# mLSTM keys and values: units of two heads and 512 columns instead of one head and 256 columns

## The edit

Two mLSTM heads lie in two neighbouring places of the ring, 2 and 3, and a unit is 128 tokens by the 512 columns of both: 24 units of 24 matmuls where there were 48. A pair of heads has its two places for two phases, and its eight units stand two by two between the small units, so that all other slots go through places 0 and 1. The output slots take fixed places; four of them lie where the tokens were. ScalarE copies a unit with three instructions (two for the keys, one for the values), TensorE adds both heads to a state of 258 columns, and the mLSTM work on the own rows (`m_turn`, `m_pairs`, `m_out` and what follows) of head h comes one phase later; that of heads 4 and 5 both comes in the last stage, beside the output projection, where that of head 5 alone was.

```diff
 PHASE = [
-    [(GK, 1), GZ[0], MZ[0], (MK, 0), MQ[0], MO[0]],
-    [(GK, 2), GZ[1], (GQ, 1), (MK, 1)],
-    [(GK, 3), MZ[1], (MK, 2), MQ[1], MO[1]],
-    [(GK, 4), (GQ, 2), (MK, 3), XZ[0], MQ[2]],
-    [(GK, 5), GZ[2], MZ[2], (MK, 4), MO[2]],
-    [XZ[1], (MK, 5)],
+    [(GK, 1), GZ[0], (MK, 0), (MK, 1), MZ[0], (MK, 2), (MK, 3), MQ[0]],
+    [(GK, 2), (GQ, 1), (MK, 4), (MK, 5), GZ[1], MO[0], (MK, 6), (MK, 7)],
+    [(GK, 3), MZ[1], (MK, 8), (MK, 9), MQ[1], (MK, 10), (MK, 11), XZ[0]],
+    [(GK, 4), (GQ, 2), (MK, 12), (MK, 13), MO[1], XZ[1], (MK, 14), (MK, 15)],
+    [(GK, 5), GZ[2], (MK, 16), (MK, 17), MZ[2], (MK, 18), (MK, 19), MQ[2]],
+    [MO[2], (MK, 20), (MK, 21), (MK, 22), (MK, 23)],
 ]
...
+SLOTS_AT = [(s, i % RING) for i, s in enumerate(BEFORE)] + [
+    ((GK, 1), 1), ((MK, 0), 2), ((MK, 1), 3), (GZ[0], 0), (MZ[0], 1), (MQ[0], 0), ((GK, 2), 1),
...
+SLOTS_AT += [((WOUT, i), at) for i, at in enumerate((RING, 0, RING + 1, 1, RING + 2, 2, 3, RING + 3))]
...
+def free_after(slot):
+
+    if place_of(slot) >= RING:
+        return unit_of(MK, MH // 2 - 1, 2 * (place_of(slot) - RING) + 1) + 1
+    past = [s for s in range(slot) if place_of(s) == place_of(slot)]
+    return last_unit(past[-1]) if past else 0
...
-                    fed = 7 * n + max(part - 1, 0)
+                    fed = 2 * (7 * n + max(part - 1, 0))
                     if fed:
                         act.wait_ge(S["m_fed"], fed)
-                    act.activation(kend[:, part % 2, :], ps[:, bank, 0:P], ACT.Copy, scale=wend[:, n, part:part + 1])
-                    act.activation(vx[:, part % 2, 0:P], ps[:, bank, P:2 * P], ACT.Copy, scale=rstd_tiles[:, part:part + 1])\
+                    both = ps[:, bank, :].rearrange("p (a n) -> p a n", a=2)
+                    for a in range(2):
+                        act.activation(kend[:, part % 2, a, :], both[:, a, 0:P], ACT.Copy, scale=wend[:, 2 * n + a, part:part + 1])
+                    act.activation(vx[:, part % 2, :, 0:P], both[:, :, P:2 * P], ACT.Copy, scale=rstd_tiles[:, part:part + 1])\
                         .then_inc(S["unit_out"], 1)
...
                 if h == GH - 1:
                     advance(ALL_UNITS)
                     split_hi(LATE)
+                    m_first(MH - 2, ALL_UNITS)
+                    turned_hi(2)
                     z_gate(h)
                     split_hi(LATE + 1)
-                    turned_hi(2)
+                    m_carried(MH - 2)
+                    m_first(MH - 1, ALL_UNITS)
                     split_hi(LATE + 2)
+                    m_square(MH - 2)
+                    m_carried(MH - 1)
                     split_hi(LATE + 3)
-                    m_first(h, ALL_UNITS)
+                    m_square(MH - 1)
                     turned_hi(3)
-                    m_carried(h)
-                    m_square(h)
...
-                pe.matmul(ps[:, 7, 0:P + 1], kend[:, part % 2, :], vx[:, part % 2, :], start=(part == 0),
-                          stop=(part == OWN - 1)).then_inc(S["m_fed"], 1)
+                for a in range(2):
+                    pe.matmul(ps[:, 7, a * (P + 1):(a + 1) * (P + 1)], kend[:, part % 2, a, :], vx[:, part % 2, a, :],
+                              start=(part == 0 and a == 0), stop=(part == OWN - 1 and a == 1), skip_group_check=True)\
+                        .then_inc(S["m_fed"], 1)
...
+                    elif kind == MK:
+                        k, term = divmod(j, TERMS)
+                        mm = pe.matmul(ps[:, bank, :].rearrange("p (a n) -> p a n", a=2),
+                                       (xn_hi, xn_hi, xn_lo)[term][:, k, part * P:(part + 1) * P],
+                                       (w_hi, w_lo, w_hi)[term][:, PAIR, k, :], start=(j == 0), stop=(j == UNIT - 1))
...
                 if c == 0:
+                    m_turn(MH - 2)
                     turn(2)
+                if c == 1:
+                    m_pairs(MH - 2)
                 if c == 2:
+                    m_out(MH - 2)
                     m_turn(MH - 1)
-                    turn(3)
                 if c == 3:
                     m_pairs(MH - 1)
                 if c == 4:
                     m_out(MH - 1)
+                if c == 6:
+                    pe.wait_ge(S["m_hs"], MH)
+                    turn(3)
```

More of the change, by code:

```diff
@@ L92 @@
 PHASE = [
-    [(GK, 1), GZ[0], MZ[0], (MK, 0), MQ[0], MO[0]],
-    [(GK, 2), GZ[1], (GQ, 1), (MK, 1)],
-    [(GK, 3), MZ[1], (MK, 2), MQ[1], MO[1]],
-    [(GK, 4), (GQ, 2), (MK, 3), XZ[0], MQ[2]],
-    [(GK, 5), GZ[2], MZ[2], (MK, 4), MO[2]],
-    [XZ[1], (MK, 5)],
-]
-SLOTS = BEFORE + [s for p in PHASE for s in p]
-FIRST_OUT = len(SLOTS)
+    [(GK, 1), GZ[0], (MK, 0), (MK, 1), MZ[0], (MK, 2), (MK, 3), MQ[0]],
[4 more added lines that the diff above has]
+    [MO[2], (MK, 20), (MK, 21), (MK, 22), (MK, 23)],
+]
+SLOTS_AT = [(s, i % RING) for i, s in enumerate(BEFORE)] + [
+    ((GK, 1), 1), ((MK, 0), 2), ((MK, 1), 3), (GZ[0], 0), (MZ[0], 1), (MQ[0], 0), ((GK, 2), 1),
+    ((GQ, 1), 0), (GZ[1], 1), (MO[0], 0), ((GK, 3), 1), (MZ[1], 0), ((MK, 2), 2), ((MK, 3), 3),
+    (MQ[1], 1), (XZ[0], 0), ((GK, 4), 1),
+    ((GQ, 2), 0), (MO[1], 1), (XZ[1], 0), ((GK, 5), 1), (GZ[2], 0), ((MK, 4), 2), ((MK, 5), 3),
+    (MZ[2], 1), (MQ[2], 0), (MO[2], 1),
+]
+FIRST_OUT = len(SLOTS_AT)
 GROUPS = D_MODEL // WCOLS
@@ L104 @@
 LATE = FIRST_OUT + GROUPS
-ROOM = {FIRST_OUT + 3: 0, FIRST_OUT + 4: 1, FIRST_OUT + 5: 2, FIRST_OUT + 7: 3}
+SLOTS_AT += [((WOUT, i), at) for i, at in enumerate((RING, 0, RING + 1, 1, RING + 2, 2, 3, RING + 3))]
+SLOTS = [s for s, _ in SLOTS_AT]
+ROOMS = 4
+PAIR = slice(2, 4)
 def place_of(slot):
-    return RING + ROOM[slot] if slot in ROOM else (FIRST_OUT - 1 if slot == FIRST_OUT + 6 else slot) % RING
-SLOTS += [(WOUT, GROUPS * r + i) for r in range(2) for i in range(GROUPS)]
-MIXED = list(range(GH, GH + 4)) + list(range(GH + MH, GH + MH + XH)) + list(range(GH - 1)) + [GH + 4, GH + 5, GH - 1]
+    return SLOTS_AT[slot][1]
+MIXED = [GH, GH + 1, GH + 2, 0] + list(range(GH + MH, GH + MH + XH)) + [1, 2, 3, 4, GH + 3, GH + 4, GH + 5, GH - 1]
 TURNS = [(0, 4), (4, 8), (8, 12), (12, 14), (14, 15), (15, 16)]
-UNITS_OF = {GATE: 2, KV: 2, GK: 4, GQ: 2, MK: NC, OWNP: 1, WOUT: 1}
+UNITS_OF = {GATE: 2, KV: 2, GK: 4, GQ: 2, MK: 1, OWNP: 1, WOUT: 1}
 PRODUCTS_OF = {GATE: 2 * KT, GQ: 2 * KT}
-TICKS = {GATE: 2, KV: 1, GK: 2, GQ: 1, MK: 1, OWNP: 1}
+TICKS = {GATE: 2, KV: 1, GK: 2, GQ: 1, MK: 2, OWNP: 1}
 IN_SLOTS = [s for s in SLOTS if s[0] in (GK, GQ, MK, OWNP)]
@@ L144, in products, with slot_for, units_of, in_units @@
     return PRODUCTS_OF.get(kind, UNIT)
-def units_of(slots):
-    return [(s, k, n, part) for s, k, n in slots for part in range(UNITS_OF[k])]
+def slot_for(kind, n):
+    return SLOTS.index((kind, n // NC * 2 + 1 if kind == MK else n))
+def units_of(parts):
+    return [(slot_for(k, n), k, n // NC, n % NC) if k == MK else (slot_for(k, n), k, n, part)
+            for k, n in parts for part in range(UNITS_OF[k])]
 FIRST_SIX = [(0, GATE, 0, 0), (0, GATE, 0, 1), (1, GK, 0, 0), (1, GK, 0, 1), (1, GK, 0, 2), (1, GK, 0, 3)]
 FIRST_BANKS = [0, 1, 4, 5, 2, 3]
-UNITS = FIRST_SIX + units_of([(s, k, n) for s, (k, n) in enumerate(SLOTS) if 2 <= s < FIRST_OUT])
+UNITS = FIRST_SIX + units_of(BEFORE[2:] + [u for p in PHASE for u in p])
 ALL_UNITS = len(UNITS)
+def in_units(slot):
+    s = slot + 1 if SLOTS[slot][0] == MK and SLOTS[slot][1] % 2 == 0 else slot
+    return [i for i, u in enumerate(UNITS) if u[0] == s]
 def last_unit(slot):
     if slot < FIRST_OUT:
-        return max(i for i, u in enumerate(UNITS) if u[0] == slot) + 1
+        return max(in_units(slot)) + 1
     return ALL_UNITS + slot - FIRST_OUT + 1
+def free_after(slot):
[3 more added lines that the diff above has]
+    return last_unit(past[-1]) if past else 0
 def loaded(slot):
@@ L190, in split_after @@
     ends = list(np.cumsum([TICKS[u[1]] * products(u[1]) for u in UNITS]))
[L191 to L195, removed]
+    starts = [phase_units(p)[0] for p in range(1, GH)]
     out, last = {}, 0
     for s in range(RING, FIRST_OUT):
-        final = (units[s] or [len(UNITS)])[0] - 1
-        came = ends[units[s - RING][-1]] + LOAD_TICKS if units[s - RING] else 0
+        final = in_units(s)[0] - 1
+        came = ends[free_after(s) - 1] + LOAD_TICKS
         needed = ends[final] - (HEAD_SPLIT_TICKS if s < len(BEFORE) else SPLIT_TICKS)
-        needed = min(needed, ahead.get(s, needed))
+        if any(free_after(s) < start <= final + 1 for start in starts):
+            needed = came
         fit = [i for i in range(last, final + 1) if ends[i] >= came]
@@ L209, in phase_units @@
 def phase_units(p):
-    counts = [sum(UNITS_OF[k] for k, _ in ph) for ph in [BEFORE] + PHASE]
+    counts = [sum(UNITS_OF[k] for k, _ in part) for part in [BEFORE] + PHASE]
     start = sum(counts[:p + 1])
@@ L228, in begun_slots @@
 def begun_slots(units):
-    return UNITS[units - 1][0] + 1
+    return max(u[0] for u in UNITS[:units]) + 1
```

(89 more changed lines are left out.)

101 lines of the change are left out of this document (51 added, 50 removed).

## What the kernel has to compute

```python
hn = rms_norm(h_res, norm_g[layer])
proj = hn @ w_in[layer].astype(f32)
(g_q, g_k, g_v, g_a, g_b, g_z,
 m_q, m_k, m_v, m_i, m_f, m_o, m_z,
 x_q, x_z) = jnp.split(proj, split_idx, axis=-1)
...
mq = m_q.reshape(bsz, seq, MLSTM_HEADS, HEAD_DIM)
mk = m_k.reshape(bsz, seq, MLSTM_HEADS, HEAD_DIM) * HEAD_DIM ** -0.5
mv = m_v.reshape(bsz, seq, MLSTM_HEADS, HEAD_DIM)
h_ml = mlstm_chunkwise(to_chunks(mq), to_chunks(mk), to_chunks(mv), ...)
h_ml = from_chunks(h_ml) * jax.nn.sigmoid(m_o).reshape(bsz, seq, MLSTM_HEADS, HEAD_DIM)
h_ml = rms_norm(h_ml, mlstm_norm_g[layer]).reshape(bsz, seq, MLSTM_W)
h_ml = h_ml * jax.nn.silu(m_z)
...
mixed = jnp.concatenate([o_gdn, h_ml, o_mem], axis=-1)
h_res = h_res + mixed @ w_out[layer].astype(f32)
return rms_norm(h_res, final_norm_g)
```

## Where the time went without the edit

| what | value |
|---|---|
| time, median of 3 runs | 549.32 us (547.86 to 552.34) |
| the profiled execution's own time | 549.04 us |
| its span, slowest core | 547.3 us (cores 540.0 to 547.3) |
| PE busy | 516.9 us, 94% |
| PE weight loads busy | 471.5 us, 86% |
| VectorE busy | 393.0 us, 72% |
| ScalarE busy | 318.0 us, 58% |
| `ps<-w_hi,xn` and `ps<-w_lo,xn`, 256 columns, L1770 | 1024 and 512 matmuls |
| `ps<-xn,w_hi` and `ps<-xn,w_lo`, 512 columns, L1764 | 384 and 192 matmuls |
| `w_raw<-in_w_in`, 1024 KB, issue to landing | 6.0 us median |
| `w_hi` of a slot (ScalarE L794) | 1915 ns |
| `w_lo` of a quarter slot (VectorE L1140) | 681 ns, x156 |

### Its profile

How to read it: one execution, slowest core, us unless ns; L and a number is a source line. 1 busy time by engine, 2 the same in 40 slices (tenths; PEclk the granted TensorE clock), 3 DMA queues, 4 the chain that set the end, 5 groups by cost and what they waited for, 6 DMA issues and landing times.

```text
span 547.3 us, 11690 instructions; the slowest of 8 cores (540.0 to 547.3 us)
## 1 busy us (share of the span) xinstructions
PE 516.9 (94%) x4780; PEld 471.5 (86%) x4780; DVE 393.0 (72%) x967; ACT 318.0 (58%) x667; POOL 35.0 (6%) x58
## 2 busy tenths in 40 slices
PE   4999999999999998999999999999998999998895
PEld 2677989889998888998889988899987899997884
DVE  3989896487376895776565869657769757787784
ACT  4978974356395528734186662469442857574722
POOL 3011100000010001100010100001000101000001
PEclk9999989999999999999999999999999999999999
DMA  8962235606004342002220231400423300454701
GB/s 195 349 236 78 78 90 180 213 2 232 1 1 157 90 129 110 1 2 87 86 80 1 77 117 59 156 1 2 154 88 95 148 1 1 138 190 156 230 1 40
DMA packets 25574, 55.46 MB, mean 101 GB/s; under 512 B 13616, under 2 KB 18480, under 8 KB 20528
## 3 DMA queue, kind: packets, MB, share of 16 engines
q1 hardware_dynamic: 25376, 54.44, 30.6%
q10 hardware_dynamic: 144, 0.26, 0.1%
HBM read 53.39 MB, written 1.31 MB: 100 GB/s over the span
## 4 chain that ended last, share of the span: by engine, by line
PE 55%; DVE 17%; ACT 13%; DMA 8%; issue 5%; POOLq 0%; SPq 0%; POOL 0%; DVEq 0%
PE ps L1770 28%; PE ps L1764 10%; DVE w_lo L1140 3%; ACT w_hi L794 2%; ACT gu_hi L784 2%; DVE kc L1248 2%; DMA xn_raw<-in_w_out 2%; PE ps L2208 2%; DMA b_pairs<-cut 2%; PE ps L1785 2%; DMA w_raw<-in_w_in 2%; DMA w_raw<-in_w_mem_kv 1%; PE ps L2221 1%; PE ps L1839 1%; PE ps L1926 1%
## 5 line engine op out<-in xcount | busy, mean ns | idle before, releaser
L1770 PE MATMUL ps<-w_hi,xn 128*128 128x256 f32 x1024 | 211.8, 293 | 3.3 <-DVE w_lo L1140 1.8
L1770 PEld LDWEIGHTS ps<-w_hi,xn 128*128 128x128 f32 x1024 | 164.9, 190 | 5.5 <-DVE w_lo L1140 2.2
L1770 PE MATMUL ps<-w_lo,xn 128*128 128x256 f32 x512 | 148.3, 290 | 0.0
L1764 PE MATMUL ps<-xn,w_hi 128*128 128x512 f32 x384 | 122.0, 398 | 1.0 <-DVE w_lo L1140 1.0
L1140 DVE TENSOR_TENSOR w_lo<-w_raw,w_hi 128x512 fp32r<-128x512 f32 x156 | 101.6, 681 | 7.1 <-ACT w_hi L794 5.1
L1770 PEld LDWEIGHTS ps<-w_lo,xn 128*128 128x128 f32 x512 | 97.4, 190 | 0.4
L1764 PEld LDWEIGHTS ps<-xn,w_hi 128*128 128x128 f32 x384 | 71.5, 190 | 17.1 <-DVE w_lo L1140 1.9
L1764 PE MATMUL ps<-xn,w_lo 128*128 128x512 f32 x192 | 75.6, 394 | 0.0
L794 ACT ACTIVATE w_hi<-w_raw 128x2048 fp32r<-128x2048 f32 x38 | 72.1, 1915 | 4.3 <-DMA w_raw<-in_w_mem_kv 3.7
L1764 PEld LDWEIGHTS ps<-xn,w_lo 128*128 128x128 f32 x192 | 36.3, 189 | 7.5
L1700 DVE TENSOR_SCALAR zed<-ps,sm 128x128 f32<-128x128 f32 x48 | 16.8, 349 | 31.1 <-PE ps L2208 30.7
(11 more groups left out here) (356 smaller groups left out, 1019.1 us busy)
## 6 DMA issues: line engine op xcount, KB each, us to landing
w_raw<-in_w_in SPq DMA_DIRECT2D x30, 1024.0 KB, 6.0
w_raw<-in_w_mem_kv SPq DMA_DIRECT2D x4, 1024.0 KB, 10.7
w_raw<-in_w_out SPq DMA_DIRECT2D x4, 1024.0 KB, 6.6
xn_raw<-in_w_out SPq DMA_DIRECT2D x4, 1024.0 KB, 9.3
x_in<-in_xt SPq DMA_DIRECT2D x7, 512.0 KB, 11.7
w_raw<-in_w_in SPq DMA_DIRECT2D x2, 512.0 KB, 10.5
mem_raw<-in_mem_t SPq DMA_DIRECT2D x1, 1024.0 KB, 10.9
mem_tok<-in_mem SPq DMA_DIRECT2D x2, 512.0 KB, 18.0
```

Of the source, the lines that this page charges most:

```text
L1764: return pe.matmul(dst, (wh, wh, wl)[term][:, k, :], (xh, xl, xh)[term][:, k, :], start=(j == 0), stop=(j == UNIT - 1))
L1770: return pe.matmul(dst, (xh, xh, xl)[term][:, k, :], (wh, wl, wh)[term][:, k, :], start=(j == 0), stop=(j == UNIT - 1))
```

## Measured

Slower: a run takes 2.4% more time than it did.

The changed kernel takes 563.56 us (median of 4 runs) where the kernel before takes 549.93 us beside it: 1.0242 times as long, with a 95% interval of 1.0187 to 1.0297. The forecast was 544.0 us. The span of the profiled execution is 561.6 us where it was 547.3 us.

The account below looks back on a forecast made before the run. The prediction took TensorE's matmul pace as the bound: 549.3 - 7 + 1.5 + 0.5 = 544.3 us, put at 544.0 us because idle time elsewhere might shrink, with a range of 538.5 to 551 us.

Parts of the forecast that it names:

- 7 us gained by wide matmuls: Key and value units of mLSTM head pairs on TensorE: about 0.3 us saved for each of 24 wide units, 7 us.
- 1.5 us lost to small slots that come late: Small weight slots through two places: 10.6 us of preparation within 13.8 us; some late behind VectorE's ordered chain, 1.5 us lost.
- 0.5 us lost in the last stage: Last stage with two mLSTM heads' own-row work: some output slots load earlier, more small work between splits, 0.5 us lost.
- The prediction's own way to slower: Most of some twenty small slots 0.5 us late, last GDN chain delayed 3 us: 555 us; slower by over 1%, chance 0.13.

## Afterwards

### Why the prediction was wrong

The prediction said 544 us, from three terms: 7 us gained by wide matmuls, 1.5 us lost to small slots that come late, 0.5 us lost in the last stage. The kernel takes 563.56 us, 13.6 us more than before. The direction was wrong, and one term did it. The prediction's own way to slower, small slots that arrive 0.5 us late and a last chain delayed by 3 us, gave 555 us: it named lateness as the danger, but priced only the direct wait for a small slot.

**Main cause.** VectorE makes the low half of each 1 MB slot of weights in four quarters, from a high half that ScalarE makes first. In the new order these halves come late: two slots of the mLSTM pair fall due together (eight quarters, 4.87 us of VectorE in one run), all others share two places of the ring, and ScalarE's high halves stand in its queue at the ends of units that are twice as long. The number that shows it: with VectorE's low halves of the six phases left out of both kernels, the changed one takes 535.72 us and the one before 545.05 us, 9.3 us in its favour, instead of 13.6 us against it. TensorE then waits for nothing over 0.3 us between 75 and 483 us, where the changed kernel has single waits of 1.88, 1.99, 2.05, 1.89 and 3.94 us. ScalarE's high halves stand at the same places of its queue in the changed kernel with and without the low halves, so they cost no such wait by themselves, only through VectorE's low halves behind them. Whether lateness or the run of eight quarters weighs more stays open, since the omission takes away both.

**The gain of the width: right.** 24 wide matmuls take 5.48 us where twice 24 narrow ones take 5.76 us. With each wide matmul split in two again and all else kept, the changed kernel took 566.47 us; that is a ratio of 1.033 to the kernel before where the wide one has 1.0242, so the width gives 0.9%, 4.8 us, in the presence of the waits, by two intervals that overlap. The cleaner measure is the pair without low halves: up to the same step of the last GDN chain TensorE was busy for 482.55 us in the kernel before and for 475.34 us in the changed one, in the mean of the eight cores. That is 7.2 us less, against the 7 us of the forecast. The rest of the 9.3 us is idle time and the last stage.

**Small slots that come late: the step that failed.** The prediction put 13.8 us (13.9 by its own terms) between the end of a slot and the need of its successor, 10.6 us of load and halves into it, "if both engines come to it at once", and took 1.5 us for the times when they don't. TensorE's own waits for the low halves of small slots were indeed small, 2.3 us in all. What the step had wrong is what a late half holds up: the waits for the GDN chain (5.9 and 3.3 us), those for a PSUM bank (3.8 us), and the clock behind them. In the place of 1.5 us stand 7.3 us more of waits and 10.2 us of lost clock. The step added durations and forgot the queues. Both engines come late: ScalarE had 16 instructions for the decays (4.8 us, from 284.50 to 289.29 us) and the copy of a unit ahead of a high half that it began at 290.04 us, though the load of that slot had been issued at least 18 us before and a load took 5.6 us to land; VectorE took quarters only at fixed points of the GDN chain. And the wait does not stay with the small slot: VectorE stood 2.81 us for the high half with the copy of the inverse behind it, so that the GDN chain on TensorE stopped as well (1.99 us, and in phase 4 3.94 us). The prediction also left the pair out of this sum: it looked at the small slots only, while the pair's eight quarters held up a PSUM copy for which TensorE waited 1.88 and 1.89 us.

Of this the Trainium skill, page "PSUM — Partial Sum Buffer", section "Engine vs sequencer instructions", says that the queues of ScalarE and VectorE are strictly first in, first out. The trace agrees: VectorE's copy of the inverse started at 292.60 us, right behind a quarter that had waited 2.81 us for something that the copy does not need.

**The clock: not in the prediction at all.** The granted clock is the share of its full 2.4 GHz that TensorE is given. Between the first and the last phase the granted clock of the changed kernel fell to about 0.5, the lower of TensorE's two levels (1.2 GHz), for some 20 us: from 273.6 us, right after TensorE had stood still for 1.88 us, again from 294 us after 1.99 us, and from about 447.8 us, within 3.94 us of standing still. At 0.53 to 0.57 over 22 us this loses 10.2 us, more than the 7.3 us by which the single waits of 0.3 us and more grew from 75 to 500 us (8.5 to 15.9 us). The kernel before has no such stretch there on any of its eight cores, nor has the changed one without low halves, so the low clock is a consequence of the late halves and no cause beside them. The Trainium skill, page "TensorE: Matmul & The Clock Gate", section "What's actually happening", has throttling as the default state and activity as what releases it; the rows agree with the two levels and with idle time ahead of each fall. But two more stops of the same kernel, of 2.05 us and 1.89 us, were followed by a clock of 1.00.

The sum closes roughly: 7.3 us of waits and 10.2 us of clock, less the 7 us, are 10.5 us, of 13.0 us by which the same step of the last GDN chain moved (503.1 to 516.1 us). A stop of 1.2 us at low clock is in both terms; some 3 us are not assigned.

**The last stage: about right.** From the same step of the last GDN chain (the norm of its query on GpSimd) to the end of the span the stage takes 44.2 us before and 45.5 us after, 1.3 us more where 0.5 us was said. The hole behind the late output weights did close (TensorE is busy for 19.09 of the 20 us from 520 us on), and the work of the second mLSTM head is the likely taker of the time, which no run shows by itself.

**Could a better order of VectorE's queue have saved it?** Not by the two tried. With the PSUM copy ahead of the eight quarters alone the kernel took 562.97 us (ratio 1.0255): the wait for the bank became an equal wait for the pair's halves. With no quarters taken ahead of need at the three places where the high half is late, the ratio was 1.0167: the chain hardly waited any more, but TensorE waited 10.1 us for low halves instead. The sum of the waits stayed at 15.9 us; the 4 us gained go with a clock that was low for less time (5.1 us lost, not 10.2). With both edits the kernel took 559.11 us (ratio 1.0191). That fits halves which are late by themselves. Whether earlier high halves on ScalarE or a fifth place in the ring would bring the gain out was not tried.

### What to carry to other kernels

When units of work are made longer or slots fewer, do not compare durations of load and preparation with the distance to the next need; follow one slot through the queue of each engine that touches it, and ask what stands ahead of it there and what stands behind it. Preparation placed by unit ends becomes coarser with the units. An engine that is 70% busy can still cost 2% of the time when its work falls due late or in lumps, and the test is cheap: leave its work out of both kernels and see whether the sign of the change turns.

### What the runs showed of the hardware

- In the changed kernel three stops of TensorE came with a clock of about one half: 10 us of it after a stop of 1.88 us, 3.5 us after one of 1.99 us, and 6.9 us that began within one of 3.94 us. At 0.50 to 0.52 that is 5.0, 1.7 and 3.4 us lost, so the first cost more than the stop itself and the other two somewhat less. And not each stop was followed by it: in the same kernel one of 2.05 us at 370.8 us and one of 1.89 us at 431.6 us had a clock of 1.00 behind them (the first three lines below). With no low halves taken ahead of need, a stop of 1.89 us at 275 us was followed by 1.00, and one of the same length at 427 us by 0.62 over the ten microseconds from 430 us (the last two lines). The kernel before had one of 1.81 us with none. From 275 to 300 us the eight cores of the changed kernel had between 0.75 and 0.92. So the price of a wait of this length varies from place to place and core to core.

```profile
273.60:283.60 10.00, 9.93 (x143) 7.08 (x144) 3.52 (x13) 4.92 (x8) 0.00 (x0) 0.50 0.22 93
371.00:376.00 5.00, 5.00 (x33) 4.51 (x34) 4.39 (x9) 3.84 (x7) 0.00 (x0) 1.00 0.00 0
431.00:436.00 5.00, 4.43 (x108) 3.36 (x109) 3.25 (x12) 0.88 (x4) 0.00 (x0) 1.00 0.51 192
...
275.00:280.00 5.00, 5.00 (x110) 3.56 (x110) 3.23 (x12) 1.43 (x5) 0.00 (x0) 1.00 0.46 187
...
430.00:440.00 10.00, 10.00 (x101) 7.28 (x102) 5.94 (x18) 7.02 (x17) 0.80 (x1) 0.62 0.01 2
```

- TensorE at the full clock takes a 512-column matmul of this type every 0.228 us and a 256-column one every 0.120 us, so doubling the columns gives only 5% (0.228 against 0.240 us).
